# Row products of the input projection with the weights stationary, turned back by TensorE, in a hybrid decoder step

## The chip, the cores and the metric

The kernel runs on one core of a Trainium2 chip. The metric is the device time of one execution in microseconds (us), less is better.

## The reference

One step of a one-layer decoder on 256 prompt tokens and 8 x 8 sample tokens, 320 tokens in all, all in float32. What matters here is the shared input projection:

```
u = rmsnorm(x, g_attn) * (1 + scale1) + shift1            # (tokens, 1024)
qa, ka, va, qb, kc, vc, ks, vs, kw, vw, gn, ga, gb = split(u @ w_in)
```

The widths of ka and va are 512 each, those of kc, vc, ks, vs, kw and vw 128 each: 1792 columns. These columns are outputs of the kernel (the new cache rows, one row a token), and at the same time operands of the attention that follows. The attention mixers (MoBA and NSA), the output projection and the feed-forward layer come after and are not touched.

## The kernel before, in words

The program is a chain of blocks; at the end of each, all engines meet at a barrier. The change lies in the first, `front_block`: it transposes x, computes the modulation vectors ("ada", loads of `w_ada` and products of 32 x 512), norms and modulates x into `uT` (1024 features in 8 tiles of 128 partitions, 320 tokens along the free axis), and multiplies with 11 slabs of `w_in`, each 1024 x 256.

Float32 accuracy comes from a split: u and each slab are written as a high and a low part in a shorter format (`uH`, `uL`, `slabH`, `slabL`, in the profile `t_f_H` and `t_f_L`), and `split_matmul` (lines 103 to 108) makes three products: high-high, high-low, low-high (lines 106 to 108 of the profile). ScalarE writes the high half of slab j (`high_part`, line 421), GpSimd the low half (`low_part`, line 240); both are kept for two slabs, so slab j can be split when slab j - 2 is used up. SyncE loads the slabs and `w_ada`.

Slabs 0 to 3 are queries. They are computed with the weights stationary (128 columns) and all 320 tokens moving, so they come out transposed: columns on partitions, tokens along the free axis, as attention wants them. Slabs 4 to 10 are the 1792 row columns. They are computed the other way (lines 331 to 343): the tokens are stationary, in tiles of 128, 128 and 64 (`T_TILES`), and the 256 columns of the slab move, so rows come out ready to store; 21 groups r, four PSUM banks in turn, copied out by VectorE (even r, line 503) and ScalarE (odd r, line 440) into `rows_p` (prompt) and `rows_s` (sample). After slabs 0 to 8 `late_ada` adds a piece of modulation: a fold (line 277) and a product with `w_ada` (line 270; not after slab 8).

At the end of the block: the gate product with `wgn` (line 347), then six groups of key columns (4 of ka, one of ks, one of kw) are transposed by TensorE out of the rows (line 360) and copied to `kaT`, `ksT` and `kwT` (lines 452, 453, 511, 512). SyncE waits for all row copies (lines 209, 210) and issues 16 stores of the rows (lines 213 to 219). The next block (`prompt_block`, line 604) begins with scores from `kaT_p` (line 656); its SyncE queue begins at line 610.

Of the kernel before, what the change touches and what calls it, by code (L numbers as in the profile page):

```python
# [110 lines left out]
def front_block(nc, sem, t, d, ps):  # L111
# [23 lines left out]
    ada_slab = [slab[:, s, :] for s in range(SLOTS)] + [t["nsa"][:, s, :] for s in range(2)]  # L135
    ada_pair = [0, 2, 4] + [2] * 9
    ada_turn = [1, 1, 1] + [n - 1 for n in range(3, 12)]
    NROWJ = 21

    with nc.Block() as block:  # L140

        @block.sync
        def _(sp):
# [62 lines left out]
            sp.dma_start(d["spill_x"], xT[:, :, :].rearrange("p k n -> p (k n)")).then_inc(spilled, 16)  # L206
            sp.dma_start(d["spill_u"], uT[:, :, :].rearrange("p k n -> p (k n)")).then_inc(spilled, 16)

            sp.wait_ge(row_dve, 11)
            sp.wait_ge(row_act, 10)  # L210
            for i in range(2):
                tok = slice(P * i, P * i + P)
                sp.dma_start(d["moba_kv_prompt"][tok, :], rows_p[:, i, RKA:RKC]).then_inc(stored, 16)
# [33 lines left out]
        def _(pe):  # L247
# [80 lines left out]
                if ct:  # L328
                    late_ada(j)

            for j in range(4, NW):
                pe.wait_ge(w_split, j + 1)
                for i, (t0, n) in enumerate(T_TILES):
                    r = 3 * (j - 4) + i
                    if r >= 4:
                        pe.wait_ge(row_dve if r % 2 == 0 else row_act, r // 2 - 1)
                    for k in range(KT):
                        c = slice(256 * k, 256 * k + 256)
                        last = split_matmul(pe, ps[2 + r % 4][0:n, 0:256], uH[:, k, t0:t0 + n], uL[:, k, t0:t0 + n],
                                            slabH[j % 2][:, c], slabL[j % 2][:, c], k == 0, k == KT - 1)  # L340
                    last.then_inc(row_mm, 1)
                if j <= N_LATE:
                    late_ada(j)

            pe.wait_ge(table_landed, 16 * (PAGE // SEG + 6))
# [1 line left out]
                last = pe.matmul(ps[7][0:24, 0:TOK], t["wgn"][:, 24 * k:24 * k + 24], uT[:, k, :],  # L347
                                 start=k == 0, stop=k == KT - 1)
            last.then_inc(gn_mm, 1)

            pe.wait_ge(row_dve, 11)
            pe.wait_ge(row_act, 10)
            pe.wait_ge(q_dve, 8)
            pe.wait_ge(q_act, 8)
            for g, c0 in enumerate([RKA, RKA + 128, RKA + 256, RKA + 384, RKS, RKW]):
                if g >= 2:
                    pe.wait_ge(kt_dve if g % 2 == 0 else kt_act, 2 * (g // 2))
                for i, (t0, n) in enumerate(T_TILES):
                    src = rows_s[:, c0:c0 + P] if i == 2 else rows_p[:, i, c0:c0 + P]
                    last = pe.transpose(ps[g % 2][:, t0:t0 + n], src, ident[0:n, 0:n])  # L360
                last.then_inc(kt_tr, 1)

        def kT_dst(g):

            if g < 4:
                return t["kaT_p"][:, g, :], t["kaT_s"][:, g, 0:NS]
            return t["ksT_p" if g == 4 else "kwT_p"][:, :], t["ksT_s" if g == 4 else "kwT_s"][:, 0:NS]

        def q_dst(m):
            n = "qaT" if m < 4 else "qbT"  # L370
            return t[n + "_p"][:, m % 4, :], t[n + "_s"][:, m % 4, 0:NS]

        def row_dst(r):
            j, i = r // 3, r % 3
            return rows_s[:, 256 * j:256 * j + 256] if i == 2 else rows_p[:, i, 256 * j:256 * j + 256]

        @block.scalar
        def _(act):
            act.wait_ge(c_loaded, 48)
            act.activation(cn[0:9, :], cn[0:9, :], ACT.Silu).then_inc(silu_done, 1)  # L380
            for k in range(1, KT, 2):
                act.wait_ge(x_tr, k + 1)
                act.activation(xT[:, k, :], ps[k % 4][:, 0:TOK], ACT.Copy).then_inc(xT_act, 1)
            act.wait_ge(xT_dve, 4)
            act.wait_ge(xT_act, 4)
            for k in range(KT):
                act.activation(sq[:, k, :], xT[:, k, :], ACT.Square).then_inc(sq_done, 1)

            def vector_copy(n):

                act.wait_ge(slab_used, 2 * n + 2)
                if n < 4:
                    src, dst = ps[5 + n % 2], modn[:, 512 * n:512 * n + 512]
                else:
                    src, dst = ps[7], t["modn2"][:, n % 2, :]
                act.activation(dst, src[:, :], ACT.Copy).then_inc(modn_done, 1)

            vector_copy(0)
            vector_copy(1)
            act.wait_ge(ss_mm, 1)  # L400
            act.activation(t["root"][:, :], ps[7][:, 0:TOK], ACT.Sqrt, bias=t["eps"][:, 0:1], scale=1.0 / D)\
               .then_inc(root_done, 1)
            vector_copy(2)

            def high_part(j):
                if j == 0:

                    act.wait_ge(x_tr, KT)
                if j == 1:

                    act.wait_ge(mod_tr, 1)
                if j >= 2:

                    if j < 6:
                        act.wait_ge(q_mm, 2 * (j - 1))
                    else:
                        act.wait_ge(row_mm, 3 * (j - 5))
                s = j % 2

                act.wait_ge(slab_landed[s], 16 * (j // 2 + 2) + (48 if j >= 2 else 0))  # L420
                act.activation(slabH[j % 2][:, :], slab[:, s, :], ACT.Copy).then_inc(w_high, 1)  # L421

            high_part(0)
            vector_copy(3)
            for k in range(KT):
                act.wait_ge(u_done, k + 1)
                act.activation(uH[:, k, :], uT[:, k, :], ACT.Copy).then_inc(u_high, 1)
            high_part(1)
            for m in range(1, 8, 2):

                p_out, s_out = q_dst(m)
                act.wait_ge(q_mm, m + 1)
                act.activation(p_out, ps[1][:, 0:SEQ], ACT.Copy).then_inc(q_act, 1)
                act.activation(s_out, ps[1][:, SEQ:TOK], ACT.Copy).then_inc(q_act, 1)
                vector_copy(4 + m // 2)
                high_part(m // 2 + 2)
            for r in range(1, NROWJ, 2):
                n = T_TILES[r % 3][1]
                act.wait_ge(row_mm, r + 1)
                act.activation(row_dst(r), ps[2 + r % 4][0:n, 0:256], ACT.Copy).then_inc(row_act, 1)  # L440
                for j in range(6, NW):

                    if r - 2 < 3 * (j - 5) - 1 <= r:
                        if j - 2 < N_LATE:
                            vector_copy(4 + j - 2)
                        high_part(j)
            act.wait_ge(gn_mm, 1)
            act.activation(t["gn"][:, :], ps[7][0:24, 0:TOK], ACT.Sigmoid)
            for g in range(1, 6, 2):
                p_out, s_out = kT_dst(g)  # L450
                act.wait_ge(kt_tr, g + 1)
                act.activation(p_out, ps[1][:, 0:SEQ], ACT.Copy).then_inc(kt_act, 1)
                act.activation(s_out, ps[1][:, SEQ:TOK], ACT.Copy).then_inc(kt_act, 1)

        @block.vector
        def _(dve):
# [38 lines left out]
            for m in range(0, 8, 2):  # L495
# [1 line left out]
                dve.wait_ge(q_mm, m + 1)  # L497
                dve.tensor_copy(p_out, ps[0][:, 0:SEQ]).then_inc(q_dve, 1)
                dve.tensor_copy(s_out, ps[0][:, SEQ:TOK]).then_inc(q_dve, 1)
            for r in range(0, NROWJ, 2):  # L500
                n = T_TILES[r % 3][1]
                dve.wait_ge(row_mm, r + 1)
                dve.tensor_copy(row_dst(r), ps[2 + r % 4][0:n, 0:256]).then_inc(row_dve, 1)
            dve.wait_ge(row_act, 10)
            dve.wait_ge(row_dve, 11)
            for c0, r0, n in ((0, RVA, 512), (512, RVS, P), (640, RVW, P)):
                dve.tensor_copy(t["rows_v"][:, c0:c0 + n], rows_s[:, r0:r0 + n])
            for g in range(0, 6, 2):
                p_out, s_out = kT_dst(g)
                dve.wait_ge(kt_tr, g + 1)  # L510
                dve.tensor_copy(p_out, ps[0][:, 0:SEQ]).then_inc(kt_dve, 1)
                dve.tensor_copy(s_out, ps[0][:, SEQ:TOK]).then_inc(kt_dve, 1)
            dve.wait_ge(q_act, 8)
            dve.tensor_scalar(t["q_out"][:, :, :, :], t["qaT_s"][:, :, 0:NS].rearrange("p g (b t) -> p b g t", t=T),
                              SCALE, None, ALU.mult)
# [1949 lines left out]
def build(nc, d):  # L2465
    with ExitStack() as persist:
# [25 lines left out]
        with ExitStack() as early:  # L2492
# [3 lines left out]
                t[name] = sb(early, name, shape)  # L2496
            with ExitStack() as temps:
                for name, shape, dt in [("root", [P, TOK], F32), ("wgn", [P, KT * 24], F32),
                                        ("vecn", [P, P], F32), ("cT", [P, 256], F32), ("modn2", [P, 2, 512], F32), ("xT", [P, KT, TOK], F32),
                                        ("uT", [P, KT, TOK], F32), ("uL", [P, KT, TOK], F32R)]:  # L2500
                    t[name] = sb(temps, name, shape, dt)
                with ExitStack() as here:
                    t["sq"] = sb(here, "sq", [P, KT, TOK])
                t["uH"] = sb(temps, "uH", [P, KT, TOK], F32R)

                for stood, parts in [([("xn", [P, 3, D]), ("cn", [9, D])], ("f_H0", "f_L0")),
                                     ([("modn", [P, 2 * D])], ("f_H1", "f_L1"))]:
                    with ExitStack() as here:
                        for name in parts:
                            t[name] = sb(here, name, [P, SLABW], F32R)  # L2510
                    for name, shape in stood:
                        t[name] = sb(temps, name, shape)
                front_block(nc, sem, t, d, ps)
# [136 lines left out]
```

## Time and profile before

| | us |
|---|---|
| median of 3 runs | 1086.98 |
| lowest and highest | 1083.48, 1087.99 |
| the profiled execution's own time | 1083.33 |
| its span | 1081.5 |

The span runs from the first instruction to the last; the profiled execution's own time is 1.8 us longer. The engines are PE (TensorE's products), PEld (its weight loads, beside them), DVE (VectorE), ACT (ScalarE), POOL (GpSimd) and SPq (issues of SyncE's queue). In a timeline row the first number is the start in us, the second the length; a product's length holds its whole way through the array, so successive products overlap, and the distance between two starts is what one costs in a row of them. "128*64 128x256" is 128 x 64 stationary and 128 x 256 moving; in `ps<-a,b` the second name is the stationary one.

### The profile page before, as it was taken

The numbers are of one execution on the slowest core, as the hardware profiler recorded it, in microseconds if no ns is written. First come the engines' busy times: TensorE is split into PE (matmuls) and PEld (weight loads), VectorE is DVE, ScalarE is ACT, GpSimd is POOL, SyncE is SP. The second block draws the span as 40 slices with busy tenths as digits, with TensorE's granted clock in tenths as the row PEclk, the third lists the DMA queues.
The fourth block names the chain that finished last, engine by engine and source line by source line (L and its number), as shares of the span: only waits on it lengthen the run. The fifth ranks groups of instructions, "written<-read, shape, count | busy, mean of one in ns | idle before, by whom it ended". The sixth has DMA issues, their size and how long they took to land. (4 is left out here: it accounts for less than half of the span.)

```text
span 1081.5 us, 25946 instructions
## 1 busy us (share of the span) xinstructions
PE 985.7 (91%) x9553; PEld 864.9 (80%) x9553; DVE 593.3 (55%) x1298; ACT 485.3 (45%) x982; POOL 87.7 (8%) x60
## 2 busy tenths in 40 slices
PE   7789996767799999999999999799997999999997
PEld 3468894556587878787878787689997999999997
DVE  1600005544576868686777776586466655554324
ACT  3323223555365656564737473634432533443223
POOL 1133430002001010000000000000000000000000
PEclk9789998768899999999999999889998999999999
DMA  9789665713958777777777776655642444443401
GB/s 329 233 265 311 242 226 168 294 68 127 363 182 280 245 255 249 258 247 269 245 253 247 256 237 204 199 153 181 223 157 77 156 155 151 143 141 140 164 0 50
DMA packets 132534, 220.18 MB, mean 204 GB/s; under 512 B 20948, under 2 KB 76753, under 8 KB 127682
## 3 DMA queue, kind: packets, MB, share of 16 engines
q1 hardware_dynamic: 127586, 185.79, 52.5%
q0 software_dynamic: 4896, 33.68, 8.3%
q8 instruction: 35, 0.57, 0.2%
q14 instruction: 17, 0.14, 0.0%
HBM read 210.99 MB, written 12.58 MB: 207 GB/s over the span
## 5 line engine op out<-in xcount | busy, mean ns | idle before, releaser
L106 PE MATMUL ps<-b_uH,b_slabH 128*128 128x320 f32 x480 | 151.4, 315 | 8.8 <-DVE b_uL L2418 5.3
L1262 PE MATMUL ps<-t_XT,t_slab 128*128 128x128 f32 x1024 | 146.0, 281 | 7.4 <-DVE t_XT L1714 7.2
L107 PE MATMUL ps<-b_uL,b_slabH 128*128 128x320 f32 x480 | 150.7, 314 | 0.0
L108 PE MATMUL ps<-b_uH,b_slabL 128*128 128x320 f32 x480 | 149.9, 312 | 0.0
L1262 PEld LDWEIGHTS ps<-t_XT,t_slab 128*128 128x128 f32 x1024 | 128.3, 193 | 24.9 <-issue 23.9
L2306 DVE TENSOR_TENSOR b_slabL<-t_slab,b_slabH 128x2048 fp32r<-128x2048 f32 (+1 forms) x52 | 109.3, 2124 | 63.9 <-ACT b_slabH L2199 63.8
L2199 ACT ACTIVATE b_slabH<-t_slab 128x2048 fp32r<-128x2048 f32 (+1 forms) x52 | 92.3, 1783 | 94.8 <-PE ps L108 87.7
L106 PEld LDWEIGHTS ps<-b_uH,b_slabH 128*128 128x128 f32 x480 | 92.4, 193 | 10.3 <-issue 6.6
L107 PEld LDWEIGHTS ps<-b_uL,b_slabH 128*128 128x128 f32 x480 | 92.5, 193 | 0.0
L108 PEld LDWEIGHTS ps<-b_uH,b_slabL 128*128 128x128 f32 x480 | 92.2, 192 | 0.0
L1733 DVE STREAM_TRANSPOSE t_Kr<-t_Kr 128x512 f32<-128x512 f32 x128 | 79.9, 675 | 10.3 <-DMA t_Kr<-cache_moba_kv 9.2
L1262 PE MATMUL ps<-t_XT,t_taps 128*128 128x128 f32 x512 | 83.4, 278 | 0.0
L1262 PEld LDWEIGHTS ps<-t_XT,t_taps 128*128 128x128 f32 x512 | 69.9, 193 | 0.7
L557 POOL DMA_INDIRECT t_nsa<-cache_nsa_kv,t_index x32 | 30.1, 940 | 391.5 <-ACT t_vsel L1553 215.8
L1553 ACT ACTIVATE t_XT<-ps 128x256 f32<-128x256 f32 (+1 forms) x88 | 36.9, 435 | 46.4 <-PE ps L1408 26.4
L106 PE MATMUL ps<-b_GH,b_slabH 128*128 (+1 forms) x176 | 54.5, 310 | 0.0
L240 POOL TENSOR_TENSOR t_f_L<-t_slab,t_f_H 128x2048 fp32r<-128x2048 f32 x10 | 46.0, 4603 | 103.6 <-ACT t_f_H L421 103.6
L107 PE MATMUL ps<-b_GL,b_slabH 128*128 (+1 forms) x176 | 54.4, 309 | 0.0
L108 PE MATMUL ps<-b_GH,b_slabL 128*128 (+1 forms) x176 | 54.4, 309 | 0.0
L106 PE MATMUL ps<-t_f_H,t_uH 128*128 128x256 f32 (+1 forms) x168 | 47.9, 285 | 1.3 <-POOL t_f_L L240 1.3
L1553 ACT ACTIVATE t_relay<-t_nsa 128x512 f32<-128x512 f32 x64 | 36.6, 622 | 27.6 <-DMA t_nsa<-cache_nsa_kv,t_index 27.5
L107 PE MATMUL ps<-t_f_L,t_uH 128*128 128x256 f32 (+1 forms) x168 | 47.2, 281 | 0.0
(397 smaller groups left out, 2017.8 us busy)
## 6 DMA issues: line engine op xcount, KB each, us to landing
t_Kr<-cache_moba_kv SPq DMA_DIRECT2D x132, 256.0 KB, 3.1
t_Vr<-cache_moba_kv SPq DMA_DIRECT2D x124, 256.0 KB, 7.6
t_slab<-w_ada SPq DMA_DIRECT2D x22, 1024.0 KB, 7.9
t_slab<-w_gu SPq DMA_DIRECT2D x22, 1024.0 KB, 5.3
t_slab<-w_in SPq DMA_DIRECT2D x17, 1024.0 KB, 5.9
t_slab<-w_down SPq DMA_DIRECT2D x11, 1024.0 KB, 5.0
t_slab<-cmp_w SPq DMA_DIRECT2D x2, 2048.0 KB
t_wkv<-cache_nsa_win SPq DMA_DIRECT2D x8, 512.0 KB, 4.9
```

Of the source, the lines that this page charges most:

```text
L106: pe.matmul(out, w_high, x_high, start=start, stop=False, **kw)
L107: pe.matmul(out, w_high, x_low, start=False, stop=False, **kw)
L108: return pe.matmul(out, w_low, x_high, start=False, stop=stop, **kw)
L240: pool.tensor_tensor(slabL[j % 2][:, :], slab[:, j % 2, :], slabH[j % 2][:, :].bitcast(F32), ALU.subtract).then_inc(w_split, 1)
L557: pool.indirect_dma_start(out=t["nsa"][:, q % 2, :], out_offset=None, in_=d["cache_nsa_kv"], in_offset=bass.IndirectOffsetOnAxis(ap=t["ind ...
L1262: return pe.matmul(out[:, P * j:P * j + P], taps(w, j, lp)[:, P * ht:P * ht + P], XT[:, w, lp, j, :, :].rearrange("p v i -> p (v i)"), sta ...
L1553: return act.activation(dst, src, ACT.Copy)
L1733: dve.transpose(Kr[:, g, :], Kr[:, g, :]).then_inc(keys_turned, 1)
L2199: act.activation(slabH[:, s, 0:values], slab[:, s, 0:values], ACT.Copy).then_inc(w_high, 1)
L2306: dve.tensor_tensor(slabL[:, s, 0:values], slab[:, s, 0:values], slabH[:, s, 0:values].bitcast(F32), ALU.subtract).then_inc(w_split, 1)
```

## The change

The 1792 row columns are now computed like the queries: 14 groups r of 128 columns, the weights stationary, all 320 tokens moving, into banks 2 and 3 in turn. VectorE (even r) and ScalarE (odd r) copy each group to a staging tensor (`stage_columns`): for the six key groups that is `kaT`, `ksT` or `kwT` itself, for the others the new `colT`, two groups deep. One group later TensorE turns the staged columns back into rows with three transposes (`turn`) into bank 4 or 5, and the same engine copies them to `rows_p` and `rows_s` (`take_rows`). The last turn stands behind the gate product. The 18 transposes at the end of the block and their copies are gone. Slabs 6 to 10 are split on ScalarE after the copies of the odd group that ends the slab before the last.

```diff
-            for j in range(4, NW):
-                pe.wait_ge(w_split, j + 1)
-                for i, (t0, n) in enumerate(T_TILES):
...
-                        last = split_matmul(pe, ps[2 + r % 4][0:n, 0:256], uH[:, k, t0:t0 + n], uL[:, k, t0:t0 + n],
-                                            slabH[j % 2][:, c], slabL[j % 2][:, c], k == 0, k == KT - 1)
...
+            def turn(r):
+
+                sources = staged(r)
+                pe.wait_ge(kt_dve if r % 2 == 0 else kt_act, 2 * (r // 2) + 2)
+                if r >= 2:
+                    pe.wait_ge(row_dve if r % 2 == 0 else row_act, 2 * (r // 2))
+                for i, (t0, n) in enumerate(T_TILES):
+                    src = sources[1] if i == 2 else sources[0][:, t0:t0 + n]
+                    last = pe.transpose(ps[4 + r % 2][0:n, P * i:P * i + P], src, ident[:, :])
+                last.then_inc(kt_tr, 1)
+
+            for r in range(NROWC):
+                j, ct = 4 + r // 2, r % 2
+                if ct == 0:
+                    pe.wait_ge(w_split, j + 1)
+                if r >= 2:
+                    pe.wait_ge(kt_dve if r % 2 == 0 else kt_act, 2 * (r // 2))
+                for k in range(KT):
+                    c = slice(256 * k + P * ct, 256 * k + P * ct + P)
+                    last = split_matmul(pe, ps[2 + r % 2][:, 0:TOK], slabH[j % 2][:, c], slabL[j % 2][:, c], uH[:, k, :],
+                                        uL[:, k, :], k == 0, k == KT - 1)
+                last.then_inc(row_mm, 1)
+                if r:
+                    turn(r - 1)
+                if ct and j <= N_LATE:
                     late_ada(j)
...
             last.then_inc(gn_mm, 1)
-
-            pe.wait_ge(row_dve, 11)
-            pe.wait_ge(row_act, 10)
...
-                for i, (t0, n) in enumerate(T_TILES):
-                    src = rows_s[:, c0:c0 + P] if i == 2 else rows_p[:, i, c0:c0 + P]
-                    last = pe.transpose(ps[g % 2][:, t0:t0 + n], src, ident[0:n, 0:n])
-                last.then_inc(kt_tr, 1)
+            turn(NROWC - 1)
...
+        def stage_columns(eng, copy, r, taken):
+
+            p_out, s_out = staged(r)
+            eng.wait_ge(row_mm, r + 1)
+            if r >= 2:
+                eng.wait_ge(kt_tr, r - 1)
+            copy(p_out, ps[2 + r % 2][:, 0:SEQ]).then_inc(taken, 1)
+            copy(s_out, ps[2 + r % 2][:, SEQ:TOK]).then_inc(taken, 1)
+
+        def take_rows(eng, copy, r, taken):
+
+            cols = slice(P * r, P * r + P)
+            eng.wait_ge(kt_tr, r + 1)
+            copy(rows_p[:, :, cols], ps[4 + r % 2][:, 0:2 * P].rearrange("p (i c) -> p i c", c=P)).then_inc(taken, 1)
+            copy(rows_s[:, cols], ps[4 + r % 2][0:NS, 2 * P:3 * P]).then_inc(taken, 1)
```

In the order of the instructions, in three places (line numbers of each file; a product reads `out<-moving,stationary`, then the size of its output). First TensorE between two groups of a row slab; before, with its first row products:

```order
L270 MATMUL ps<-t_slab,t_cT 32x512 x3
L106 MATMUL ps<-t_f_H,t_uH 128x256 [waits f_w_split]
L107 MATMUL ps<-t_f_L,t_uH 128x256
L108 MATMUL ps<-t_f_H,t_uL 128x256
L106 MATMUL ps<-t_f_H,t_uH 128x256
```

and now, after the second group of slab 4:

```order
L108 MATMUL ps<-t_uH,t_f_L 128x320
L349 MATMUL ps<-t_ident,t_kaT_p 128x128 [waits f_row_act,f_kt_act]
L349 MATMUL ps<-t_ident,t_kaT_p 128x128
L349 MATMUL ps<-t_ident,t_kaT_s 64x128
L106 MATMUL ps<-t_uH,t_f_H 128x320 [waits f_kt_act]
L107 MATMUL ps<-t_uL,t_f_H 128x320
```

A turn of three transposes now stands between two groups, and it waits for a staging copy and for the row copy two groups back.

Second, TensorE at the end of the block, before:

```order
L108 MATMUL ps<-t_f_H,t_uL 64x256
L347 MATMUL ps<-t_uT,t_wgn 24x320 [waits f_table]
L347 MATMUL ps<-t_uT,t_wgn 24x320 x7
L360 MATMUL ps<-t_ident,t_rows_p 128x128 [waits f_q_dve,f_q_act,f_row_act,f_row_dve]
L360 MATMUL ps<-t_ident,t_rows_p 128x128
L360 MATMUL ps<-t_ident,t_rows_s 128x64
```

and now:

```order
L349 MATMUL ps<-t_ident,t_kwT_s 64x128
L370 MATMUL ps<-t_uT,t_wgn 24x320 [waits f_table]
L370 MATMUL ps<-t_uT,t_wgn 24x320 x7
L349 MATMUL ps<-t_ident,t_colT 128x128 [waits f_row_act,f_kt_act]
L349 MATMUL ps<-t_ident,t_colT 128x128
L349 MATMUL ps<-t_ident,t_colT 64x128
L150 UNCONDITIONAL_BRANCH
```

The six groups behind the gate product are gone; the last turn, whose rows are still to be copied, took their place.

Third, ScalarE around the high half of the last slab (the last row that writes `t_f_H`), before:

```order
L440 ACTIVATE t_rows_s<-ps 64x256 [waits f_row_mm]
L396 ACTIVATE t_modn<-ps 128x512 [waits f_slab_used]
L421 ACTIVATE t_f_H<-t_slab 128x2048 [waits f_slab_landed1,f_row_mm]
L440 ACTIVATE t_rows_p<-ps 128x256 [waits f_row_mm] x2
L421 ACTIVATE t_f_H<-t_slab 128x2048 [waits f_slab_landed0,f_row_mm]
```

and now:

```order
L439 ACTIVATE t_f_H<-t_slab 128x2048 [waits f_slab_landed1,f_row_mm]
L456 ACTIVATE t_colT<-ps 128x256 [waits f_kt_tr,f_row_mm]
L456 ACTIVATE t_colT<-ps 128x64
L456 ACTIVATE t_rows_p<-ps 128x2x128 [waits f_kt_tr]
L456 ACTIVATE t_rows_s<-ps 64x128
L439 ACTIVATE t_f_H<-t_slab 128x2048 [waits f_slab_landed0,f_row_mm]
```

Before, two row copies stood ahead of the last high half, the second of them of a group of the slab between; now the copies ahead of it belong to the slab whose buffer it takes, or to a group before that.

## Rows read from the trace of the kernel before

**Rows 1.** The page, busy time, share of the span and instructions of each engine
```profile
PE 985.7 (91%) x9553; PEld 864.9 (80%) x9553; DVE 593.3 (55%) x1298; ACT 485.3 (45%) x982; POOL 87.7 (8%) x60
```
**Rows 2.** Timeline of TensorE, a query slab and the first row slab
```profile
81.18 0.41 PE L106 MATMUL ps<-t_uH,t_f_H 128*128 128x320 f32 x1
...
88.33 0.95 PE L277 MATMUL ps<-t_fold,t_modn 128*128 128x9 f32 x8
...
91.06 0.39 PE L106 MATMUL ps<-t_f_H,t_uH 128*128 128x256 f32 x1
91.29 0.28 PE L107 MATMUL ps<-t_f_L,t_uH 128*128 128x256 f32 x1
...
99.64 0.95 PE L277 MATMUL ps<-t_fold,t_modn 128*128 128x9 f32 x8
...
102.38 0.39 PE L106 MATMUL ps<-t_f_H,t_uH 128*128 128x256 f32 x1
```
**Rows 3.** Timeline of TensorE, ScalarE and GpSimd around the last slab
```profile
144.95 0.95 PE L277 MATMUL ps<-t_fold,t_modn 128*128 128x9 f32 x8
145.76 0.36 PE L106 MATMUL ps<-t_f_H,t_uH 128*128 128x256 f32 x1
...
149.19 1.90 ACT L421 ACTIVATE t_f_H<-t_slab 128x2048 fp32r<-128x2048 f32 x1
...
151.17 4.57 POOL L240 TENSOR_TENSOR t_f_L<-t_slab,t_f_H 128x2048 fp32r<-128x2048 f32 x1 [7.59 <-ACT t_f_H L421]
...
155.80 0.39 PE L106 MATMUL ps<-t_f_H,t_uH 128*128 128x256 f32 x1 [1.31 <-POOL t_f_L L240]
```
**Rows 4.** Timeline of TensorE at the end of the block
```profile
164.47 4.49 PE L347 MATMUL ps<-t_uT,t_wgn 128*24 128x320 f32 x16
168.88 0.44 PE L360 MATMUL ps<-t_ident,t_rows_p 128*128 128x128 f32 x2
169.25 0.27 PE L360 MATMUL ps<-t_ident,t_rows_s 64*128 64x64 f32 x1
169.46 0.44 PE L360 MATMUL ps<-t_ident,t_rows_p 128*128 128x128 f32 x2
...
175.19 1.96 PE L656 MATMUL ps<-t_kaT_p,t_qaT_p 64*128 64x128 f32 x16 [2.52 <-PEq L140]
```
**Rows 5.** Timeline of VectorE and ScalarE at the end of the block
```profile
164.57 0.41 DVE L503 COPY t_rows_s<-ps 64x256 f32<-64x256 f32 x1 [5.18 <-PE ps L108]
165.09 0.69 DVE L507 COPY t_rows_v<-t_rows_s 64x512 f32<-64x512 f32 x3
...
170.13 0.38 ACT L452 ACTIVATE t_kaT_p<-ps 128x256 f32<-128x256 f32 x1 [0.72 <-PE ps L360]
170.41 0.22 ACT L453 ACTIVATE t_kaT_s<-ps 128x64 f32<-128x64 f32 x1
...
172.62 0.28 DVE L514 TENSOR_SCALAR t_q_out<-t_qaT_s 128x256 f32<-128x256 f32 x1
...
173.57 0.23 DVE L520 TENSOR_SCALAR t_index<-t_table,t_seg_col 128x8 uint32<-128x8 int32 x1
```
**Rows 6.** Timeline of SyncE's queue, first and last stores, first issue of the next block
```profile
165.02 0.34 SPq L213 DMA_DIRECT2D moba_kv_prompt<-t_rows_p  x1
...
170.40 4.24 SPq L219 DMA_DIRECT2D nsa_win_sample<-t_rows_s  x8
175.16 1.81 SPq L610 DMA_DIRECT2D spill_q<-t_q_out  x4
```
**Rows 7.** Timeline of TensorE, eight transposes in the next block
```profile
187.91 1.97 PE L675 MATMUL ps<-t_ident,t_S_p 128*128 128x128 f32 x8 [2.53 <-DVE t_S_p L876]
```
**Rows 8.** Groups of 0 to 330 us, the same transposes: busy us, mean ns
```profile
L675 PE MATMUL ps<-t_ident,t_S_p 128*128 128x128 f32 x72 | 12.0, 319 | 6.8 <-DVE t_S_p L876 6.1 <-ACT t_PT_p L785 0.8
```
**Rows 9.** Busy time by windows; the third number from the end is the granted clock
```profile
170.00:172.00 2.00, 1.85 (x10) 1.01 (x9) 0.68 (x3) 1.00 (x4) 0.00 (x0) 1.00 0.98 262
...
188.00:190.00 2.00, 1.88 (x8) 1.48 (x8) 1.97 (x3) 2.00 (x11) 0.00 (x0) 0.50 1.10 356
```

More of the change, by code:

```diff
@@ L137, in front_block, with staged @@
     ada_turn = [1, 1, 1] + [n - 1 for n in range(3, 12)]
-    NROWJ = 21
+    NROWC = 14
+    colT = t["colT"]
+    def staged(r):
+        if r < 4:
+            return t["kaT_p"][:, r, :], t["kaT_s"][:, r, 0:NS]
+        if r in (10, 12):
+            return t["ksT_p" if r == 10 else "kwT_p"][:, :], t["ksT_s" if r == 10 else "kwT_s"][:, 0:NS]
+        return colT[:, r % 2, 0:SEQ], colT[:, r % 2, SEQ:TOK]
     with nc.Block() as block:
@@ L207, in _ @@
             sp.dma_start(d["spill_u"], uT[:, :, :].rearrange("p k n -> p (k n)")).then_inc(spilled, 16)
-            sp.wait_ge(row_dve, 11)
-            sp.wait_ge(row_act, 10)
+            sp.wait_ge(row_dve, NROWC)
+            sp.wait_ge(row_act, NROWC)
             for i in range(2):
@@ L329, in _ @@
                     late_ada(j)
-            for j in range(4, NW):
-                pe.wait_ge(w_split, j + 1)
-                for i, (t0, n) in enumerate(T_TILES):
[L334 to L338, printed above, removed]
-                        last = split_matmul(pe, ps[2 + r % 4][0:n, 0:256], uH[:, k, t0:t0 + n], uL[:, k, t0:t0 + n],
-                                            slabH[j % 2][:, c], slabL[j % 2][:, c], k == 0, k == KT - 1)
-                    last.then_inc(row_mm, 1)
-                if j <= N_LATE:
+            def turn(r):
[3 more added lines that the diff above has]
+                    pe.wait_ge(row_dve if r % 2 == 0 else row_act, 2 * (r // 2))
+                for i, (t0, n) in enumerate(T_TILES):
+                    src = sources[1] if i == 2 else sources[0][:, t0:t0 + n]
[15 more added lines that the diff above has]
+                if ct and j <= N_LATE:
                     late_ada(j)
@@ L349, in _ @@
             last.then_inc(gn_mm, 1)
-            pe.wait_ge(row_dve, 11)
-            pe.wait_ge(row_act, 10)
[L353 to L357, printed above, removed]
-                for i, (t0, n) in enumerate(T_TILES):
-                    src = rows_s[:, c0:c0 + P] if i == 2 else rows_p[:, i, c0:c0 + P]
-                    last = pe.transpose(ps[g % 2][:, t0:t0 + n], src, ident[0:n, 0:n])
-                last.then_inc(kt_tr, 1)
[L363 to L367, printed above, removed]
+            turn(NROWC - 1)
         def q_dst(m):
@@ L371, in q_dst @@
             return t[n + "_p"][:, m % 4, :], t[n + "_s"][:, m % 4, 0:NS]
-        def row_dst(r):
-            j, i = r // 3, r % 3
-            return rows_s[:, 256 * j:256 * j + 256] if i == 2 else rows_p[:, i, 256 * j:256 * j + 256]
+        def stage_columns(eng, copy, r, taken):
[10 more added lines that the diff above has]
+            copy(rows_s[:, cols], ps[4 + r % 2][0:NS, 2 * P:3 * P]).then_inc(taken, 1)
         @block.scalar
@@ L416, in high_part @@
                     else:
-                        act.wait_ge(row_mm, 3 * (j - 5))
+                        act.wait_ge(row_mm, 2 * (j - 5))
                 s = j % 2
@@ L436, in _, with act_copy @@
                 high_part(m // 2 + 2)
[L437 to L446, printed above, removed]
+            def act_copy(dst, src):
+                return act.activation(dst, src, ACT.Copy)
+            for r in range(1, NROWC, 2):
+                stage_columns(act, act_copy, r, kt_act)
+                if r >= 3:
+                    take_rows(act, act_copy, r - 2, row_act)
+                j = 6 + r // 2
+                if j < NW:
+                    if j - 2 < N_LATE:
+                        vector_copy(4 + j - 2)
+                    high_part(j)
             act.wait_ge(gn_mm, 1)
             act.activation(t["gn"][:, :], ps[7][0:24, 0:TOK], ACT.Sigmoid)
[L449 to L453, printed above, removed]
+            take_rows(act, act_copy, NROWC - 1, row_act)
         @block.vector
@@ L499, in _ @@
                 dve.tensor_copy(s_out, ps[0][:, SEQ:TOK]).then_inc(q_dve, 1)
[L500 to L505, printed above, removed]
+            for r in range(0, NROWC, 2):
+                stage_columns(dve, dve.tensor_copy, r, kt_dve)
+                if r >= 2:
+                    take_rows(dve, dve.tensor_copy, r - 2, row_dve)
+            take_rows(dve, dve.tensor_copy, NROWC - 2, row_dve)
+            dve.wait_ge(row_act, NROWC)
+            dve.wait_ge(row_dve, NROWC)
             for c0, r0, n in ((0, RVA, 512), (512, RVS, P), (640, RVW, P)):
                 dve.tensor_copy(t["rows_v"][:, c0:c0 + n], rows_s[:, r0:r0 + n])
[L508 to L512, printed above, removed]
             dve.wait_ge(q_act, 8)
@@ L2498, in build @@
                 for name, shape, dt in [("root", [P, TOK], F32), ("wgn", [P, KT * 24], F32),
-                                        ("vecn", [P, P], F32), ("cT", [P, 256], F32), ("modn2", [P, 2, 512], F32), ("xT", [P, KT, TOK], F32),
+                                        ("vecn", [P, P], F32), ("cT", [P, 256], F32), ("modn2", [P, 2, 512], F32), ("colT", [P, 2, TOK], F32), ("xT", [P, KT, TOK], F32),
                                         ("uT", [P, KT, TOK], F32), ("uL", [P, KT, TOK], F32R)]:
```

## The prediction

> **What bounds the kernel now.** The page comes first: TensorE is busy 91% of the span, ahead of its own weight loads at 80% and VectorE at 55% [rows 1], so work taken off TensorE is worth its time wherever TensorE is what ends a stage. The edit lies in the first block of the program, so I read that block alone in the timeline, from TensorE's first row product at 91.06 us to the start of the next block at 175.19 us. Up to the gate product at 164.47 TensorE goes from product to product and waits once, 1.31 us, for the low half of the last slab [rows 2 to 4]. There TensorE is the bound.
>
> The end of the block is different. After its last row product TensorE does the small gate product (168.88 - 164.47 = 4.41 us), then 18 transposes, and is idle 2.52 us before the next block starts [rows 4]. VectorE's last instruction begins at 173.57 and takes 0.23 us [rows 5]. SyncE's queue is the last: from the moment when all rows are copied out it issues 16 stores, the first at 165.02, the last eight of them from 170.40 for 4.24 us, to 174.64; the next block's first issue on the same queue stands at 175.16 [rows 6]. That piece is 9.62 us, and the barrier opens 0.5 us behind it. What releases the stores is the last copy of a row (VectorE's at 164.57, 0.41 us [rows 5]), which lies ahead of the gate product and of the transposes. **The number that decides this change is therefore the moment at which the last row is copied**, and not the time that TensorE saves.
>
> **Products removed and added.** Before, one slab is 72 products of 256 columns (48 with 128 stationary columns, 24 with 64), from 91.06 to 99.64: 8.58 us, 0.12 each [rows 2]. Now it is 48 products of 320 columns. The query slabs of the same block have just this shape: 81.18 to 88.33, 7.15 us, which includes a slow first step [rows 2]. Over seven slabs the products go from 60.06 to 50.05 us: -10.0 us.
>
> **Turns added inside the stretch.** Each of the 14 column groups is turned back by three transposes. The nearest row is the kernel's own: one group of three goes from 168.88 to 169.46, 0.58 us [rows 4]; the third transpose now has 64 stationary and 128 moving columns in place of 128 and 64, which I price the same. Between products and such work there is a seam: behind other work the second product follows the first after 0.23 us (91.06, 91.29) and not after 0.12, so 0.11 us [rows 2]. The slab price of 7.15 holds one seam; the second group of a slab now has one too, except in the first slab, where no turn lies between: six more, 0.66 us. For the way into a turn no row gives a size; between nothing and the 0.11 of the way out I take 0.05. 13 turns stand ahead of the gate product: 13 x 0.63 = 8.2 us. The bounds: 0.58 a turn below; above, the rate of transposes where the clock is granted at 0.50 (1.2 GHz), eight in 1.97 us, so 0.74 a turn, and 0.11 for the seam, 0.85 [rows 7, 9]. I take the low side because the stretch is at full clock: from 170 to 172 us, where TensorE did nothing but transposes, the grant is 1.00 [rows 9].
>
> **The wait removed.** The 1.31 us came from the order on ScalarE: the high half of the last slab was queued behind a row copy of the slab between, so it ran at 149.19, and GpSimd's low half took from 151.17 for 4.57 us, to 155.74 [rows 3]. Now ScalarE has only two pairs of copies ahead of it, some 1.3 us after the last product of the slab before the last but one; high half (1.90) and low half (4.57) end 7.9 us after that product. TensorE needs 0.6 + 0.8 + 3.5 + 0.6 + 3.5 + 0.6 = 9.6 us (turn, fold, group, turn, group, turn) before it wants them. For the slabs before it, the copy of the late vector stands ahead: 0.6 + 2.7 + 0.5 + 1.9 + 4.6, ready 10.3 us after the product, wanted after 12.3 or more. So no wait is left, with 1.7 us or more to spare.
>
> **The sum up to the gate product.** 91.06 + 50.05 + 0.66 + 8.2 + four late vectors of 2.74 (99.64 to 102.38) + the last fold of 0.81 (144.95 to 145.76) = 161.7, where before it stood at 164.47 [rows 2 to 4]: 2.8 us earlier. With the two bounds of the turn: 161.1 and 164.6.
>
> **The end of the block.** The last group's turn is placed behind the gate product. So the last row is copied only after the gate product (4.41), the turn until ScalarE sees it (169.46 to 170.13, 0.67) and two copies (170.13 to 170.63, 0.50) [rows 4, 5]; SyncE follows 0.04 us behind a copy (164.98, 165.02). Its first store is issued at 161.7 + 5.6 = 167.3, in place of 165.02. The 16 stores are the same and cost 9.62 us as before, and nothing hides them: they end at 176.9, the next block begins at 177.4 and not at 175.16: **+2.3 us**. VectorE has less behind the rows than before (three copies, 0.69, then the run from 172.62 to 173.80, 1.18 [rows 5]): done at 169.2, covered by the stores. The 18 transposes at the end and their 12 copies, 3.7 us, are gone, but the stores covered them already, so they give nothing. 28 staging copies and 28 row copies of 0.22 to 0.4 us replace 21 + 12; VectorE is idle most of this stretch (5.18 us before its copy at 164.57 [rows 5]), and ScalarE has only the 1.9 us high halves beside them, and each staging pair is issued a whole group, 3.5 us, before TensorE wants it, so they cost nothing; without that cover a pair would cost 0.65. The next block begins after TensorE was idle for 9 us and not for 2.5. The next block's work runs at a grant of 0.50 in any case (188 to 190 us [rows 9]), so I put 0.1 on it, bounds 0 and 0.5. What follows is untouched.
>
> Total: +2.4 us. The profiled execution took 1083.33 us, so its sum is 1085.7. It lies 3.65 below the median of the three runs, 1086.98, and the prediction is for a median: **1089.4 us**.
>
> **Rivals.** *Stores that go out faster.* If the issue time on SyncE's queue hangs on what the transfer engines do at that moment, it may shrink: at the shortest issue seen, 0.34 us, 16 take 5.4 and the block ends 4.2 earlier, -1.8 us in all (1085.2). At best VectorE decides, 169.2, which with the barrier gives 169.7 against 175.16: -5.5 (1081.5). Against it: the four issues of the next block take 1.81 us, 0.45 each, in a quiet stretch [rows 6], and the stores' own traffic comes with them as before. Together 0.12.
>
> *A dearer turn, which makes it slower.* If at the seams nothing of the transposes overlaps, so that each costs the 0.319 us that one is busy [rows 8] and not the 0.19 between starts, a turn is 0.96 + 0.11 = 1.07, 0.44 more than mine, 13 times: +5.7, in all +8.1, 1095.1 us. The change is slower by over 0.5% from a turn of 0.86 us. For it: this trace has no transposes between products of the split kind. Against it: the seams that are there cost 0.1. Chance 0.15. The Trainium skill (TensorE: Matmul & The Clock Gate, Part 4: PE-mode transpose) puts a transpose inside a kernel at about 275 ns, which would make a turn 0.83 us and the change +5.0 us, an estimate from that page. The starts in rows 4 lie 0.19 us apart and speak against it.
>
> *A lower clock in the row stretch.* If transposes strewn among the products brought the grant to 0.50, the 50 us of products would take 100, 1139 us. The grant of 1.00 from 170 to 172 us stands against it: 0.02. The same section of the Trainium skill says that transposes do not count as busy for the clock gate.
>
> *It does not free TensorE.* Should a slab come late (a load, or GpSimd slowed by VectorE's extra copies), the 2.8 us are eaten by waits and the total is +5.2, 1092.2. The spare of 1.7 us or more speaks against it: 0.08.
>
> **Numbers.** The forecast, +1.7 to +5.3 by the bounds of the turn, has 0.63. The runs of the kernel before spread over 4.5 us, so 0.5%, 5.4 us, is about what a measurement can tell from no change. Range 1082.5 to 1095.0: the low end leaves out only the best of the first rival, the high end the clock and half of the dear turns. Faster by over 0.5%: 0.05, that first rival's best case with some scatter. Slower by over 0.5%: 0.10 from the dearer turn, 0.02 from the clock, 0.03 from late slabs and the forecast's upper edge, 0.15. Within: 0.80.
>
> **What would show it.** Right: the gate product at about 161.7, no wait for the last slab, turns of 0.6 to 0.7 us, the first store at 167.3, the last issue ended at 176.9, the next block at 177.4. Wrong: a first store before 165, stores issued in well under 9 us, turns over 0.8 us, or TensorE waiting for a staging copy.

## The result and the profile after

The changed kernel takes 1083.56 us (median of 19 runs, 1077.70 to 1090.01), the kernel before in the same series 1086.30 us. The ratio is 0.9969, 95% interval 0.9954 to 0.9984: 0.16 to 0.46% faster. A second series gave 1084.07 against 1085.19 us, 0.9986 (0.9964 to 1.0008), which includes no change. The forecast was 1089.4 us, 2.4 us slower; by the medians the change was 2.7 us faster in the first series and 1.1 in the second, inside the forecast range and on the other side of no change.

Spans of single executions scatter by several us, so I count places in the first block from its first row product, at 91.06 us before and 90.44 after. All figures of the table are differences of starts in the timelines.

| from the first row product, us | before | forecast | after | after, second profile |
|---|---|---|---|---|
| gate product | 73.41 | 70.6 | 66.00 | 66.00 |
| first store issued | 73.96 | 76.2 | 71.63 | 71.62 |
| next block's first issue | 84.10 | 86.3 | 81.79 | 81.81 |

In both profiles of the changed kernel the block is 2.3 us shorter, where 2.3 us longer was forecast. The whole difference, 4.6 us, is there at the gate product already. TensorE's timeline of the changed kernel at the first turns shows it (start us, length us, engine, line, op, out<-moving,stationary):

```profile
90.44 0.41 PE L106 MATMUL ps<-t_uH,t_f_H 128*128 128x320 f32 x1
...
97.59 0.38 PE L349 MATMUL ps<-t_ident,t_kaT_p 128*128 128x128 f32 x2
97.81 0.27 PE L349 MATMUL ps<-t_ident,t_kaT_s 128*64 128x128 f32 x1
97.92 0.96 PE L287 MATMUL ps<-t_fold,t_modn 128*128 128x9 f32 x8
...
104.28 0.38 PE L349 MATMUL ps<-t_ident,t_kaT_p 128*128 128x128 f32 x2
104.50 0.27 PE L349 MATMUL ps<-t_ident,t_kaT_s 128*64 128x128 f32 x1
104.52 0.39 PE L106 MATMUL ps<-t_uH,t_f_H 128*128 128x320 f32 x1
104.76 0.30 PE L107 MATMUL ps<-t_uL,t_f_H 128*128 128x320 f32 x1
```

The first slab of products takes 90.44 to 97.59, 7.15 us, to the hundredth the price taken from the query slabs [rows 2]. A turn is three starts 0.11 us apart: 97.59 to 97.92 ahead of a fold, 0.33 us; between two groups 104.28 to 104.52, 0.24, and 0.09 more at the first product behind it, whose follower starts after 0.24 us and not after 0.15. So a turn with its seams (the extra time on the way in and out) costs 0.33. The forecast had 0.63, and 0.11 for the way out. TensorE's queue holds no wait in this stretch any more. Its waits from the first row product to the next block's scores, once before and once after (engine, line, waited for: us in total, times, longest); first the kernel before:

```profile
PE ps L656 <- PEq L140: 2.5, 1, 2.5
PE ps L106 <- POOL t_f_L L240: 1.3, 1, 1.3
```

and the changed kernel:

```profile
PE ps L668 <- PEq L150: 10.9, 1, 10.9
```

The wait for the last slab is gone, and TensorE now stands idle for 10.9 us at the end of the block in place of 2.5. SyncE's queue in the changed kernel says why; it answers to rows 6:

```profile
162.07 0.34 SPq L223 DMA_DIRECT2D moba_kv_prompt<-t_rows_p  x1
...
167.45 4.26 SPq L229 DMA_DIRECT2D nsa_win_sample<-t_rows_s  x8
172.23 1.81 SPq L622 DMA_DIRECT2D spill_q<-t_q_out  x4
```

From 162.07 to 167.45 + 4.26 = 171.71 are 9.64 us of issues, against 9.62 before, and 0.5 us later the next block begins. The stores are released by ScalarE's last row copy, at 161.72 for 0.26 us, behind the gate product and the last turn (timelines of TensorE and ScalarE, changed kernel):

```profile
156.44 4.49 PE L370 MATMUL ps<-t_uT,t_wgn 128*24 128x320 f32 x16
...
161.72 0.26 ACT L456 ACTIVATE t_rows_s<-ps 64x128 f32<-64x128 f32 x1
```

So TensorE frees 7.4 us, and the block's end gets 2.3 of them.

### The profile page after: what moved, and what is told of

It reads as the page before. It is cut to its first block and busy times, and to the rows that moved or that the text cites. A ratio compares the mean times of both kernels' runs of the same rounds, so it can differ in the third digit from the quotient of the medians.

```text
span 1081.7 us, 25704 instructions
## 1 busy us (share of the span) xinstructions
PE 981.0 (91%) x9409; PEld 860.9 (80%) x9409; DVE 594.9 (55%) x1309; ACT 487.4 (45%) x994; POOL 87.8 (8%) x60
## 5 line engine op out<-in xcount | busy, mean ns | idle before, releaser
L106 PE MATMUL ps<-t_uH,t_f_H 128*128 128x320 f32 x176 | 58.3, 331 | 3.3 <-DVE t_uL L565 3.3
L107 PE MATMUL ps<-t_uL,t_f_H 128*128 128x320 f32 x176 | 55.5, 316 | 0.0
L108 PE MATMUL ps<-t_uH,t_f_L 128*128 128x320 f32 x176 | 55.5, 315 | 0.0
```

The lines of the kernel that those rows point to most:

```text
L106: pe.matmul(out, w_high, x_high, start=start, stop=False, **kw)
L107: pe.matmul(out, w_high, x_low, start=False, stop=False, **kw)
L108: return pe.matmul(out, w_low, x_high, start=False, stop=stop, **kw)
```

## The experiments

Times of the first block are counted from the first row product of each profile. The block's end stands for the next block's first issue. "Measured: 0.9949" and the like is the ratio of the run's time to the kernel before in the same series, with its 95% interval.

**The last turn ahead of the gate product.** On TensorE and ScalarE:

```diff
+            turn(NROWC - 1)
             pe.wait_ge(table_landed, 16 * (PAGE // SEG + 6))
...
             last.then_inc(gn_mm, 1)
-            turn(NROWC - 1)
...
+            take_rows(act, act_copy, NROWC - 1, row_act)
             act.wait_ge(gn_mm, 1)
             act.activation(t["gn"][:, :], ps[7][0:24, 0:TOK], ACT.Sigmoid)
-            take_rows(act, act_copy, NROWC - 1, row_act)
```

> The last group's turn stands ahead of the gate product, on TensorE and on ScalarE; nothing else differs from the changed kernel. Theory (the first block ends 9.6 us of stores plus 0.5 us behind the last row copy): the last row copy ends at about 158.0 us instead of 162.0, the first store and the start of the next block move 4.1 us earlier (next block at about 168.1), and the run is 4 us (0.4%) faster than the changed kernel, about 7 us faster than the kernel before. Rival (what TensorE has to do sets the time, not the stores): its work is the same, so the next block starts where it did, at 172.2, and the time is that of the changed kernel.

Measured: 0.9949 (0.9926 to 0.9971). First store at 68.01 in place of 71.63, block's end at 78.29 in place of 81.79: 3.5 us earlier (4.1 expected; the turn waits 0.77 us for the row copies of two groups back, which ScalarE makes behind the last staging copies, so the gate product starts at 67.27 in place of 66.00). TensorE has the same work, and it even ends later; what moved forward is the last row copy. The stores hold the block.

**Every turn twice.**

```diff
-                for i, (t0, n) in enumerate(T_TILES):
+                for i, (t0, n) in 2 * list(enumerate(T_TILES)):
                     src = sources[1] if i == 2 else sources[0][:, t0:t0 + n]
```

> Every turn is done twice in place, so 42 transposes more. Theory (a turn between products costs its three starts, 0.11 us apart, that is 0.33, as the first changed profile reads): the gate product starts 13 x 0.33 = 4.3 us later than in the changed kernel at most, at 160 to 161 us, and the whole is 4 to 4.6 us slower than the changed kernel. Rival (the price of the prediction, 0.58 a turn): 7.5 us later, at 164.

Measured: 1.0046 (1.0020 to 1.0071). The gate product, in a profile whose first row product starts at 92.00:

```profile
162.28 4.49 PE L370 MATMUL ps<-t_uT,t_wgn 128*24 128x320 f32 x16
```

That is 70.28, 4.28 us later than the changed kernel's 66.00: 0.33 for each of 13 turns. Block's end at 86.39, 4.6 later, with the doubled last turn. Three transposes more cost 0.33 a turn, not 0.58.

**What the 0.58 was.** In the kernel before, the third transpose of a key group reads 128 partitions of prompt rows, so the sample keys are not computed; only work of the same kind is done in their place:

```diff
-                    src = rows_s[:, c0:c0 + P] if i == 2 else rows_p[:, i, c0:c0 + P]
-                    last = pe.transpose(ps[g % 2][:, t0:t0 + n], src, ident[0:n, 0:n])
+                    src = rows_p[:, i % 2, c0:c0 + P]
+                    last = pe.transpose(ps[g % 2][:, t0:t0 + P], src, ident[:, :])
```

> The kernel before, in which the third transpose of each of the six key groups reads 128 partitions of the prompt rows instead of the 64 of the sample rows (the sample's keys are then not computed, only work of the same kind). Theory (the 0.58 us of such a group was not three starts of 0.19 but three of 0.11 and a stall where a stationary operand of 64 partitions follows one of 128 and back): the groups of three come in 0.33 to 0.40 us where nothing is waited for. Rival (transposes out of this loop cost 0.19 each): 0.56 to 0.58 as before.

TensorE's weight loads in the kernel before:

```profile
168.88 0.20 PEld L360 LDWEIGHTS ps<-t_ident,t_rows_p 128*128 128x128 f32 x2 [0.53 <-issue]
169.25 0.13 PEld L360 LDWEIGHTS ps<-t_ident,t_rows_s 64*128 64x128 f32 x1 [0.17 <-issue]
169.45 0.20 PEld L360 LDWEIGHTS ps<-t_ident,t_rows_p 128*128 128x128 f32 x2
```

and its products in the experiment:

```profile
168.53 0.88 PE L360 MATMUL ps<-t_ident,t_rows_p 128*128 128x128 f32 x6
```

Six transposes in 0.88 us, of which the last one's own length is 0.27: 0.12 from start to start, 0.37 a group. Before, two loads of 128 partitions are done in 0.20 us, then the load engine stands for 0.17 before the operand of 64 partitions. With another operand in its place the group falls from 0.58 to 0.37, by 0.21. In the changed kernel the third operand has 128 partitions and 64 columns, and there is no such gap. That the shape of the third transpose makes the gap is shown. The edit changed two things of it at once, its 64 partitions and its 64 moving columns, to 128 each, as the change did too; which of the two it is, and what in the engine does it, is not shown. The block's end stays at 84.24 (84.10 before), though the transposes are done half a microsecond earlier: the stores cover them.

**The order on ScalarE.** In the kernel before, the high halves of slabs 6, 8 and 10 stand one row copy earlier:

```diff
-                    if r - 2 < 3 * (j - 5) - 1 <= r:
+                    if r - 2 < 3 * (j - 5) - 2 <= r:
```

> The kernel before with one edit on ScalarE: the high halves of slabs 6, 8 and 10 stand one row copy earlier in its queue. Theory (the 1.31 us wait for the last slab comes from that order): no wait of TensorE for the last slab, its products start at once after those of slab 9, and the gate product, the first store and the next block all come 1.3 to 1.5 us earlier, measured from the end of the query slabs. Rival (GpSimd or the slab's load is late of itself): the wait stays within 0.3 us of what it was.

Measured: no wait of TensorE for GpSimd in the stretch. The gate product, with the first row product at 91.64:

```profile
163.49 4.49 PE L347 MATMUL ps<-t_uT,t_wgn 128*24 128x320 f32 x16
```

That is 71.85 (73.41 before); first store at 72.40, block's end at 82.67 (84.10): 1.43 us earlier. That edit of one number in the kernel before brings the block's end forward by 1.4 us, where the whole change brings 2.3. Its single run of 1091.68 us is no measure of so little.

**The stores as their columns are finished.** In the changed kernel; `rows_upto(r)` waits until VectorE and ScalarE have each made r row copies:

```diff
-            sp.wait_ge(row_dve, NROWC)
-            sp.wait_ge(row_act, NROWC)
...
+            rows_upto(8)
+            for i in range(2):
+                sp.dma_start(d["moba_kv_prompt"][toks[i], :], rows_p[:, i, RKA:RKC]).then_inc(stored, 16)
+            sp.dma_start(d["moba_kv_sample"], rows_s[:, RKA:RKC]).then_inc(stored, 16)
+            rows_upto(12)
...
+            rows_upto(NROWC)
```

> The same 16 stores, but the cache rows of the finished column groups are issued as soon as their groups are copied; behind the last row copy only the two window stores of the prompt and the eight of the sample are left. Theory (the stores end the block): 6.2 us of issues instead of 9.6 are left behind 162.1, the next block starts 3.4 us earlier, at 168.8, and the run is 3 us faster than the changed kernel. Rival (something else ends the block, or the issue time is set by the transfers): the next block starts at 172, no gain.

Measured: 0.9926 (0.9899 to 0.9953). Block's end at 76.47, 5.3 us earlier, more than the 3.4 expected. The issues left behind the last copy are also shorter:

```profile
162.76 0.82 SPq L234 DMA_DIRECT2D nsa_win_prompt<-t_rows_p  x2
164.04 3.07 SPq L236 DMA_DIRECT2D nsa_win_sample<-t_rows_s  x8
```

The eight window stores of the sample take 3.07 us in place of 4.26, the two of the prompt 0.82 in place of 1.9 (with 0.46 us of no issue behind them); in all 4.35 us, where the expectation had 6.2. The same issues are shorter when the others do not stand in a row ahead of them. So the issue time does depend on what went before, as the prediction's first rival said, but with the same 16 stores in a row it came out the same, 9.64 and 9.62.

**The same in the kernel before.** The stores are issued in the same three parts there; no other edit.

> The kernel before with its 16 stores issued as column groups are finished, as in e3. Counted from the first row product. Theory (in the kernel before the stores end the block only just: VectorE, whose last work waits for the gate product and the 18 transposes, is 0.8 us ahead of them): the next block starts 0.8 us earlier than the 84.1 us of the kernel before, at 83.3, because VectorE then decides, and the run cannot be told from the kernel before. With e3 at 76.5 this makes the change worth 6.8 us without the stores in the way, where it is worth 2.3 with them. Rival (the stores are as much in the way before as after): 5.3 us earlier, 78.8, and a run 0.5% faster.

Measured: 1.0005 (0.9976 to 1.0035), block's end at 83.30, 0.80 earlier. The window stores are out at 169.33, and the barrier waits for VectorE (timelines of SyncE's queue and VectorE):

```profile
166.56 2.77 SPq L226 DMA_DIRECT2D nsa_win_sample<-t_rows_s  x8
...
173.84 0.23 DVE L527 TENSOR_SCALAR t_index<-t_table,t_seg_col 128x8 uint32<-128x8 int32 x1
174.58 1.81 SPq L617 DMA_DIRECT2D spill_q<-t_q_out  x4
```

With the stores in three parts the change takes the block's end from 83.30 to 76.47, 6.8 us; with all stores last, 2.3. That is not yet the worth of the 18 transposes and 12 copies that it deletes: the gate product alone comes 7.5 us earlier (73.46 and 65.97), and from there to the block's end the two kernels take 9.84 and 10.50 us, since the last turn and its stores still stand behind the gate product. The deleted work pays in the two kernels that follow, where that stretch falls to 5.88 and 5.21 us.

**Both edits, and one store for the window.** The first is the turn ahead of the gate product together with the stores in three parts:

> Both edits of e1 and e3. Theory: last row copy at 158.0, 6.2 us of issues, next block at about 164.7, 7.5 us earlier than in the changed kernel; the time about 7 us (0.65%) below the changed kernel and 10 us (0.9%) below the kernel before. Rival (the gain of an early block end is given back in the next block, whose clock then starts low, as the first pair of profiles hints: 2.9 us earlier there, nothing left at 258 us): the next block starts at 164.7 all the same, but less than half of the 7.5 us is left in the total.

Measured: 0.9905 (0.9875 to 0.9934), median 1076.17 us; gate product at 67.29, block's end at 73.17, 8.6 us before the changed kernel's (7.5 expected, again shorter issues). The median lies 7.4 us below the changed kernel's 1083.56. The two stand in different series and each ratio has some 2 to 3 us of interval, but nothing shows that half of the gain is given back in the next block, as the expectation's rival had it. Then the sample's eight window stores as one (the two waits of the next block that count the stores are changed to match):

```diff
-            for b in range(NB):
-                sp.dma_start(d["nsa_win_sample"][b, WIN - T:WIN, :],
-                             rows_s[T * b:T * b + T, RKW:ROWW]).then_inc(stored, 16)
+            sp.dma_start(d["nsa_win_sample"][:, WIN - T:WIN, :], rows_s[:, RKW:ROWW]).then_inc(stored, 16)
```

> e4 with the eight window stores of the sample issued as one. Theory (in e4 the stores end at 72.7 us from the first row product and the gate product with its sigmoid at about 72.3): the stores end at about 69.6, then ScalarE's sigmoid decides, and the next block starts 0.3 to 0.5 us earlier than the 73.2 of e4; the time is that of e4. Rival (the stores alone decide): next block at 70.2, 3 us earlier than e4.

Measured: 0.9894 (0.9853 to 0.9934), median 1074.53 us of four runs, the lowest here, though by the time alone it cannot be told from the 1076.17 us without this edit. Gate product again at 67.29, block's end at 72.50, 0.7 earlier (0.3 to 0.5 expected). It is no longer SyncE's: the stores are out at 160.11, ScalarE's sigmoid of the gate product ends last:

```profile
159.41 0.70 SPq L235 DMA_DIRECT2D nsa_win_sample<-t_rows_s  x1
...
161.53 0.43 ACT L474 ACTIVATE t_gn<-ps 24x320 f32<-24x320 f32 x1 [2.58 <-PE ps L376]
...
162.22 1.83 SPq L627 DMA_DIRECT2D spill_q<-t_q_out  x4
```

**TensorE kept busy to the end of the block.** 17 gate products into a bank that nobody reads, behind the last turn of the changed kernel:

```diff
             turn(NROWC - 1)
+            for n in range(17):
+                pe.matmul(ps[3][0:24, 0:TOK], t["wgn"][:, 24 * (n % KT):24 * (n % KT) + 24], uT[:, n % KT, :],
+                          start=True, stop=True)
```

> The changed kernel with 17 extra gate products into an unused bank after the last turn, so that TensorE is busy under the stores until just before the next block. Theory (where the first block ends does not depend on TensorE there): the first store and the start of the next block stay at 162.1 and 172.2 us. On the clock: if the low clock at the start of the next block costs the 2 to 3 us that the first pair of profiles hints at, the next block's first 16 score products take 1.16 us instead of 2.08, the block is 2 us or more shorter than the changed kernel's 86 us, and the run is 2 us faster; the rival (the clock settles its own way within the block, and a warm start is worth only the first scores) gives under 1 us and a run that cannot be told from the changed kernel's.

Measured: 1.0001 (0.9982 to 1.0020) of the kernel before, where the unedited changed kernel in the same series gave 0.9986 (0.9964 to 1.0008): no gain to be told. First store and block's end stay, at 71.63 and 81.51. With TensorE busy until then, the first 16 score products take 1.16 us in place of 2.08 (the grant is 1.00 from 172.0 to 173.6 us, where in the changed kernel it is 0.50 from 172 to 175), and the next group starts 2.51 us behind them in place of 3.42; the second block lasts 85.1 us, where the changed kernel's lasts 85.9: the expectation's rival, under 1 us.

**The changed kernel again.**

> The changed kernel unedited, for a second profile and more times. Theory: from the end of the query slabs to the next block 83.6 us as in its first profile, within 0.3; the second block's length differs from the first profile's 85.9 us by the moments at which the clock changes, so by up to some us either way. Rival: the second block is always longer than in the kernel before (83.1) by 2 us or more, so that part of the gain is given back in every execution.

Measured as in the table above: the first block's places agree to 0.02 us. The second block, from its first issue to the third block's first product, lasts 85.9 and 85.8 us in the two profiles. In the kernel before it was 83.1, which looked like 3 us given back. But with the first block edited in the experiments and the second untouched, it took 85.9, 88.1 and 88.0 in the kernels built on the one before, and 85.1 to 88.1 in those built on the changed one. The 83.1 is the shortest of twelve profiles, and no systematic loss shows; at most 0.9 us, in the first two score groups, is a cold start. How the rest hangs on the moments at which the grant changes is left open.

## Why the prediction was wrong

- **Products, right.** 7.15 us a slab was forecast and measured.
- **Turns, wrong, and the sign with them.** The step that failed is "turns added inside the stretch", 13 x 0.63 and six seams: 8.9 us forecast. Measured: 66.00 less products, vectors and fold (50.05 + 10.96 + 0.81) leaves 4.2 us, 0.32 a turn with its seams, outside the bounds of 0.58 and 0.85. The error of 4.7 us is the whole distance between the forecast block and the measured one (4.6). I took the nearest group whole, 0.58, called it a lower bound and priced 64 columns the same as 64 partitions. The group held a gap that stood in the rows of the weight loads, which I had not put beside it: 0.58 in place of 0.37, 13 x 0.21 = 2.7 us. The seams, 1.3 us, were put on top, while the measured 0.32 holds them; the last 0.7 us is the 0.05 a turn between 0.37 and 0.32. The rival that went the other way, a turn of 1.07, took the 0.319 us of one transpose's length for its cost, and was further off still.
- **The Trainium skill's figure.** A transpose here has a length of 0.27 us and costs 0.11 in a row. The Trainium skill (TensorE: Matmul & The Clock Gate, Part 4: PE-mode transpose) gives about 275 ns for one of 128 x 128 in bf16 in a kernel. That agrees with the length and not with the cost in a row; the forecast's estimate of +5.0 us by that page took a length for a distance between starts. The grant is 1.00 from 90.50 to 156.40 us with 13 turns among the products. The rule in the same section of the Trainium skill, that transposes do not count as busy for the clock gate, changed nothing here.
- **The wait removed, right**: none is left, and its cause was the order on ScalarE, as the kernel before with that order alone edited shows.
- **The end of the block, right in its mechanism.** The moment of the last row copy decides; 5.6 us from gate product to first store, 9.6 of issues and 0.5 for the barrier were forecast, 5.63, 9.64 and 0.52 measured. Transposes and copies deleted at the end give nothing as long as the stores cover them, as forecast, and the last turn behind the gate product costs 3.5 us.
- **The rival of faster stores** names something real, but it was not what happened: the issue time was the same.
- **The cold start** was put at 0.1, bounds 0 and 0.5; it costs 0.9 us against a fully warm start, and 0.14 against the kernel before (next group 3.42 behind the first scores in place of 3.28), since there the grant was down to 0.59 from 175 to 177 us already (0.50 in the changed kernel from 172 to 175).

## What to carry to other kernels

Price an instruction in a stream by the distance between starts, read together with the weight loads beside it, and look for a gap before pricing a group as a whole; a bound is only one if nothing in it can go away. At a barrier, ask which copy releases the last queue of stores: here moving one turn of 0.3 us ahead of a product of 4.4 us, and issuing stores when their columns are done, brought the block's end 8.6 us forward, where 7.4 us freed on TensorE had brought 2.3. A table of places counted from one event inside the block made differences of 0.1 us readable, where spans scatter by several us.

## What the hardware showed beyond that

A transpose of 64 partitions with 64 moving columns between ones of 128 and 128 held the weight loads for 0.17 us and made the group of three 0.21 us longer; one of 64 stationary columns, with 128 partitions and 128 moving columns, did not. The same eight small stores took from 2.8 to 4.4 us to issue on SyncE's queue: 2.77 to 3.07 where the three largest stores had been issued over 14 us before, 4.00 to 4.39 where all stood in one row.
